# A fused decoder block on one core: x's row scale leaves Q and K, the last output parts come out one at a time, and work is reordered around h's transposes

### What is the reference?

```python
def reference(x, norm_mix, w_in, conv_a_w, q_norm, k_norm, w_out_a, w_out_b, w_o,
              norm_ffn, w_up, ffn_conv_w, ffn_conv_b, w_down):
    xn = rmsnorm(x, norm_mix)                      # eps 1e-6
    z = xn @ w_in                                  # B | C | X | Q | K | V | G_A | G_B, 1024 columns each
    branch_a = (bg * causal_dwconv(cg * xa, conv_a_w)) @ w_out_a
    qh = rmsnorm(heads(q), q_norm)                 # 8 heads of 128
    kh = rmsnorm(heads(k), k_norm)
    o = attention(qh, kh, heads(v))                # causal over the 256 tokens
    branch_b = o @ w_out_b
    merged = sigmoid(ga) * branch_a + sigmoid(gb) * branch_b
    x = x + merged @ w_o                           # this is h
    hn = rmsnorm(x, norm_ffn)
    u = causal_dwconv(hn @ w_up, ffn_conv_w) + ffn_conv_b
    gate, val = u[..., :D_FF], u[..., D_FF:]
    return x + (silu(gate) * val) @ w_down
```

### What does the change do?

- The squares of x come from x itself (token-major, x_tok) with ScalarE's accumulating Square, so VectorE's folds and TensorE's four totalling matmuls leave. x is loaded early, between two units of the stream, in two transfers instead of four.
- Q and K are evicted without the row scale. Their own RMS norm then uses EPS times (mean square + EPS) of the token in the place of EPS, computed by GpSimd and VectorE.
- The broadcast of x's row scale moves from the end of the first section into K's section, and VectorE's normalization of x with it. Two of the loops are written out.
- Head 0's scores come after three of the four gate tiles instead of two.
- Around h's transposes: both halves of the first w_up unit's first half go ahead of the last transpose, the first half of the second unit goes behind it, and the broadcast of h's row scale goes between two half tiles. h's transposes use other PSUM banks. ScalarE and VectorE split the third and fourth unit in another order.
- At the end the parts are closed one at a time. The last part is cut in two pieces of 128x256 in banks of their own; its sum so far is added to h ahead, and its last piece is stored by ScalarE's queue.

```diff
...
@@ -53,6 +53,7 @@
 PAIRS = FT // 2
 HALF = D // 2
 OUT_PARTS = [(t, c) for t in range(TT) for c in range(2)]
+OUT_PIECES = [(t, c * HALF, (c + 1) * HALF) for t, c in OUT_PARTS[:3]] + [(1, HALF, HALF + HALF // 2), (1, HALF + HALF // 2, D)]
 
 
 PC_CONV_A = 0
...
@@ -108,12 +110,11 @@
         gflat = gates[:].rearrange("p a t d -> p (a t d)")
         qflat = qkv[:].rearrange("p s t d -> p (s t d)")
         sq_tmp = gflat[:, 0:1024].rearrange("p (t d) -> p t d", t=TT)
-        xT_cols = qflat[:, 2048 - KT:4096]
+        xT_cols = qflat[:, 4096 - KT:6144]
         nm_first = xT_cols[:, 0:KT]
         xT_feat = xT_cols[:, KT:KT + 2048].rearrange("p (k t) -> p k t", k=KT)
-        xT_sq = gflat[:, 2048:4096].rearrange("p (k t) -> p k t", k=KT)
-        x_sums = xT_sq[:, 0, :]
-        xn_feat = qflat[:, 4096:6144].rearrange("p (k t) -> p k t", k=KT)
+        x_sq = gflat[:, 2048:4096].rearrange("p (t d) -> p t d", t=TT)
+        xn_feat = xT_feat
         u_feat = qflat[:, 0:2048].rearrange("p (k t) -> p k t", k=KT)
         conv_feat = qflat[:, 2048:4096].rearrange("p (k t) -> p k t", k=KT)
         a_feat = qflat[:, 4096:6144].rearrange("p (k t) -> p k t", k=KT)
@@ -133,7 +134,7 @@
         zb = banks[0:4]
         qkT_ps, score_ps, probsT_ps, o_ps = banks[4:8]
         tb = banks[4:8]
-        r_ps = {"x": banks[5], "h": banks[0]}
+        r_ps = {"x": banks[5], "h": banks[2]}
 
 
         def feature_banks(n):
@@ -149,9 +150,11 @@
             return pair[:, :, SEQ:2 * SEQ]
 
         up_pairs = bank_pairs[2:4]
-
-
-        x_landed = [[sem(f"x_landed{t}_{c}") for c in range(2)] for t in range(TT)]
+        h_banks = [banks[4], banks[5], banks[0], banks[1]]
+        piece_banks = banks[0:3] + banks[4:6]
+
+
+        x_landed = [sem(f"x_landed{t}") for t in range(TT)]
         gffn_landed, prm_landed = sem("gffn_landed"), sem("prm_landed")
         raw_landed = [sem(f"raw_landed{s}") for s in range(SLOTS)]
 
...
@@ -241,14 +241,21 @@
                     load_xT(4)
             sp.dma_start(prm[:], params).then_inc(prm_landed, 16)
 
-            with sp.Fori(1, U_FFN // SLOTS) as i:
-                for s in range(SLOTS):
-                    sp.wait_ge(lo_ready, i * SLOTS + (s + 1 - SLOTS))
-                    sp.dma_start(raw[:, s, :], unit_at(i * SLOTS + s)).then_inc(raw_landed[s], 16)
-
-            sp.wait_ge(feat_done, U_OUTB - U_X)
+            def load_unit(i, s):
+                sp.wait_ge(lo_ready, i * SLOTS + (s + 1 - SLOTS))
+                sp.dma_start(raw[:, s, :], unit_at(i * SLOTS + s)).then_inc(raw_landed[s], 16)
+
+            load_unit(1, 0)
+            load_unit(1, 1)
             load_x(0)
             load_x(1)
+            load_unit(1, 2)
+            load_unit(1, 3)
+            with sp.Fori(2, U_FFN // SLOTS) as i:
+                for s in range(SLOTS):
+                    load_unit(i, s)
+
+            sp.wait_ge(feat_done, U_OUTB - U_X)
             sp.dma_start(g_ffn, norm_ffn.to_broadcast([P, D])).then_inc(gffn_landed, 16)
 
 
@@ -264,11 +271,10 @@
             with sp.Fori(3, PAIRS) as j:
                 for n, slot in enumerate((1, 2, 0)):
                     load_ffn(slot, unit_at(j * 3 + (U_FFN - 1 + n)), j * 3 + (U_FFN - 2 + n))
-            for n, (t, c) in enumerate(OUT_PARTS):
-                part = slice(c * HALF, (c + 1) * HALF)
+            for n, (t, a, b) in enumerate(OUT_PIECES[:-1]):
                 sp.wait_ge(out_ready, n + 1)
-                sp.dma_start(out[t * P:(t + 1) * P, part], out_tok[:, t, part]).then_inc(out_stored, 16)
-            sp.wait_ge(out_stored, 16 * len(OUT_PARTS))
+                sp.dma_start(out[t * P:(t + 1) * P, a:b], out_tok[:, t, a:b]).then_inc(out_stored, 16)
+            sp.wait_ge(out_stored, 16 * len(OUT_PIECES))
 
 
         @block.gpsimd
@@ -284,10 +290,11 @@
             pool.affine_select(out=mask[:, 1, :], in_=mask[:, 1, :], compare_op=ALU.is_ge, fill=MASKED, base=0,
                                pattern=[[-1, P]], channel_multiplier=1).then_inc(mask_ready, 1)
             pool.wait_ge(half_ready, 1)
+            pool.wait_ge(x_squared, TT)
+            pool.tensor_scalar(sst[:], ssh[:, :, 0], 1.0 / D, EPS, ALU.mult, ALU.add).then_inc(x_rms_step, 1)
             pool.wait_ge(x_rms_step, 1)
             pool.tensor_tensor(rx[:], sst[:], half[:, 0:TT], ALU.pow).then_inc(x_rms, 1)
-            pool.wait_ge(ssq_ready, 4)
-            pool.tensor_scalar(rqk[:], ssq[:], 1.0 / P, EPS, ALU.mult, ALU.add).then_inc(qk_rms_step, 1)
+            pool.tensor_scalar(eps_x[:], sst[:], EPS, None, ALU.mult).then_inc(eps_ready, 1)
             pool.wait_ge(qk_rms_step, 1)
             pool.tensor_tensor(rqk[:].rearrange("p t s h -> p (t s h)"), rqk[:].rearrange("p t s h -> p (t s h)"),
                                half[:], ALU.pow).then_inc(qk_rms, 1)
...
@@ -355,20 +360,23 @@
                     if s % 2:
                         c = s // 2
                         act.wait_ge(weights_used, i * SLOTS + (s + 1))
-                        if squares and i == 0:
-                            act.wait_ge(x_rms, 1)
                         if not squares and c == 0:
                             act.wait_ge(xn_split, 1)
+                            act.wait_ge(x_rms, 1)
                         for t in range(TT):
-                            done = act.activation(qkv[:, bass.ds(i, 1), t, c * 512:(c + 1) * 512].rearrange("p a d -> p (a d)"),
-                                                  zb[2 * c + t][:], ACT.Copy, scale=rx[:, t:t + 1])
-                            if not squares:
-                                done.then_inc(qkv_copied, 1)
+                            into = qkv[:, i, t, c * 512:(c + 1) * 512]
+                            if squares:
+                                act.activation(into, zb[2 * c + t][:], ACT.Copy)
+                            else:
+                                act.activation(into, zb[2 * c + t][:], ACT.Copy, scale=rx[:, t:t + 1]).then_inc(qkv_copied, 1)
                         if squares:
                             for t in range(TT):
-                                act.activation(sq_tmp[:, t, :], zb[2 * c + t][:], ACT.Square,
-                                               scale=rx[:, t:t + 1]).then_inc(qk_squared, 1)
+                                act.activation(sq_tmp[:, t, :], zb[2 * c + t][:], ACT.Square).then_inc(qk_squared, 1)
                     split_ahead(s, i + 1)
+                    if i == 0 and s == 1:
+                        for t in range(TT):
+                            act.wait_ge(x_landed[t], 16)
+                            act.activation(x_sq[:, t, :], x_tok[:, t, :], ACT.Square, accum_out=ssh[:, t, 0:1]).then_inc(x_squared, 1)
                     if s % 2 and squares:
                         act.wait_ge(ssq_ready, i * 2 + (c + 1))
 
@@ -382,7 +390,6 @@
                                scale=prm[:, PC_KN:PC_KN + 1]).then_inc(qkT_ready, 1)
 
             qkv_section(0, True)
-            act.wait_ge(xn_ready, 1)
             qkv_section(1, True)
             qkv_section(SEC_V, False)
 
@@ -455,7 +462,7 @@
             def hT_hi_part(b):
                 c, t = divmod(b, 2)
                 act.wait_ge(h_turned, b + 1)
-                act.activation(acts[:, 1, 4 * c:4 * c + 4, 0, t * P:(t + 1) * P], tb[b][:].rearrange("p (k t) -> p k t", k=4),
+                act.activation(acts[:, 1, 4 * c:4 * c + 4, 0, t * P:(t + 1) * P], h_banks[b][:].rearrange("p (k t) -> p k t", k=4),
                                ACT.Copy).then_inc(hT_hi, 1)
 
             h_squares(0)
@@ -466,9 +473,9 @@
             h_squares(2)
             hT_hi_part(1)
             hT_hi_part(2)
+            split_hi(2, ffn_landed, 16, U_FFN)
+            h_squares(3)
             hT_hi_part(3)
-            h_squares(3)
-            split_hi(2, ffn_landed, 16, U_FFN)
             split_hi(3, ffn_landed, 16, U_FFN)
 
 
@@ -542,6 +549,9 @@
                 silu(u, j * 4 + 2 * u + 1)
                 act.wait_ge(s_product, j * 2 + u + 1)
                 act.activation(acts[:, 0, 2 + u, 0, :], s_pair[:, u, :], ACT.Copy).then_inc(s_hi, 1)
+            t, a, b = OUT_PIECES[-1]
+            act.wait_ge(out_ready, len(OUT_PIECES))
+            act.dma_start(out[t * P:(t + 1) * P, a:b], out_tok[:, t, a:b]).then_inc(out_stored, 16)
 
 
         @block.vector
@@ -578,23 +588,10 @@
                                          in1=acts[:, 1, k, 0, :].bitcast(F32),
                                          op0=ALU.mult, op1=ALU.subtract).then_inc(xT_ready, 1)
 
-            for k, c in FIRST[0:12]:
+            for k, c in FIRST:
                 if c == 0:
                     xT_lo_part(k)
                 quarter_lo_part(k, c)
-            dve.wait_ge(x_squared, 1)
-            for n, tiles in enumerate((4, 2, 1)):
-                into = xT_sq[:, 0:tiles, :]
-                dve.tensor_tensor(into, into, xT_sq[:, tiles:2 * tiles, :], ALU.add).then_inc(x_summed if tiles == 1 else x_folded, 1)
-                if tiles > 1:
```

(137 more changed lines are left out.)

### Where does the old version spend its time?

The page is one execution under the profiler, slowest core; times in us unless marked ns, Lnnn a source line. Parts: engine busy times, 40 slices in busy tenths (PEclk is TensorE's granted clock), DMA queues, the critical chain, the costliest instruction groups (busy, mean ns, idle before and its releaser), DMA issues.

```text
span 456.9 us, 6405 instructions
## 1 busy us (share of the span) xinstructions
PE 452.3 (99%) x2306; PEld 385.3 (84%) x2306; DVE 345.9 (76%) x470; ACT 255.5 (56%) x313; POOL 11.6 (3%) x19
## 2 busy tenths in 40 slices
PE   8999999999999999999999999999999999999997
PEld 7888888888888888888888888888888888888885
DVE  4789674686764689868567569989988988988874
ACT  6887654746555554355334537667655656655631
POOL 1000130000000000000000030000000000000000
PEclk9999999999999999999999999999999999999999
DMA  8997755425255434456685245246555555556002
GB/s 260 336 333 255 300 184 184 179 98 184 93 184 185 181 134 160 170 185 230 235 323 184 88 184 212 76 185 220 229 184 186 181 189 197 178 194 216 37 1 92
DMA packets 14993, 84.76 MB, mean 186 GB/s; under 512 B 1664, under 2 KB 2048, under 8 KB 5632
## 3 DMA queue, kind: packets, MB, share of 16 engines
q1 hardware_dynamic: 14832, 84.39, 51.3%
q10 hardware_dynamic: 144, 0.14, 0.1%
HBM read 83.47 MB, written 1.05 MB: 185 GB/s over the span
## 4 chain that ended last, share of the span: by engine, by line
PE 93%; DVE 2%; DMA 2%; SPq 1%; ACT 1%; issue 0%
PE bank L908 27%; PE bank L889 15%; PE bank L890 15%; PE bank L891 15%; PE bank L910 14%; DMA raw<-stream 2%; PE bank L958 1%; PE bank L1067 1%; PE bank L999 1%; PE bank L990 1%; PE bank L1015 1%; SPq L230 1%; DVE qkv L882 1%; PE bank L1007 1%; DVE gates L588 0%; SPq L234 0%
## 5 line engine op out<-in xcount | busy, mean ns | idle before, releaser
L552 DVE TENSOR_TENSOR w_lo<-raw,w_hi 128x2048 fp32r<-128x2048 f32 x73 | 166.7, 2289 | 41.0 <-ACT w_hi L310 40.7
L310 ACT ACTIVATE w_hi<-raw 128x2048 fp32r<-128x2048 f32 x73 | 139.1, 1914 | 36.2 <-PE bank L891 32.4
L908 PE MATMUL bank<-acts,w_hi 128*128 128x512 f32 x544 | 136.8, 393 | 0.0
L889 PE MATMUL bank<-w_hi,acts 128*128 128x512 f32 x312 | 123.7, 397 | 0.0
L890 PE MATMUL bank<-w_lo,acts 128*128 128x512 f32 x312 | 121.7, 390 | 0.0
L891 PE MATMUL bank<-w_hi,acts 128*128 128x512 f32 x312 | 121.7, 390 | 0.0
L908 PEld LDWEIGHTS bank<-acts,w_hi 128*128 128x128 f32 x544 | 98.3, 189 | 18.1 <-DVE acts L791 0.2
L910 PEld LDWEIGHTS bank<-acts,w_lo 128*128 128x128 f32 x544 | 74.5, 190 | 5.5
L910 PE MATMUL bank<-acts,w_lo 128*128 128x256 f32 x544 | 76.1, 282 | 0.0
L891 PEld LDWEIGHTS bank<-w_hi,acts 128*128 128x128 f32 x312 | 58.6, 188 | 12.5
L889 PEld LDWEIGHTS bank<-w_hi,acts 128*128 128x128 f32 x312 | 58.7, 188 | 11.2
(11 more groups left out here) (101 smaller groups left out, 295.0 us busy)
## 6 DMA issues: line engine op xcount, KB each, us to landing
raw<-stream SPq DMA_DIRECT2D x73, 1024.0 KB, 4.8
raw<-stream SPq DMA_DIRECT2D x16, 256.0 KB, 7.4
x_tok<-x SPq DMA_DIRECT2D x4, 256.0 KB, 5.8
out<-qkv SPq DMA_DIRECT2D x4, 256.0 KB, 2.1
qkv<-xT SPq DMA_DIRECT2D x3, 256.0 KB, 6.8
qkv<-norm_ffn SPq DMA_DIRECT2D x1, 512.0 KB, 8.2
qkv<-xT ACTq DMA_DIRECT2D x1, 132.0 KB, 3.6
qkv<-xT SPq DMA_DIRECT2D x1, 128.0 KB, 5.6
```

Source lines behind the costliest of these rows:

```text
L310: act.activation(w_hi[:, slot, :], raw[:, slot, :], ACT.Copy).then_inc(hi_ready, 1)
L552: dve.tensor_tensor(w_lo[:, slot, :], raw[:, slot, :], w_hi[:, slot, :].bitcast(F32), ALU.subtract).then_inc(lo_ready, 1)
L889: pe.matmul(out_, st(0), mv(0), start=start, stop=False)
L908: pe.matmul(pair[:, a, :], weight_tile(0, k), operand(k, slice(0, 2 * SEQ)), start=k == 0, stop=False)
```

### How long did it take before?

| | |
|---|---|
| time, median of 3 runs | 458.73 us (457.99 to 459.88) |
| the profiled execution's own time | 458.81 us |
| its span in the profile | 456.9 us |
| granted TensorE clock, all 40 slices | 9 (90% or more of full speed); mean 1.00 |
| PE busy (matmuls) | 452.3 us, 99% |
| PEld busy (weight loads) | 385.3 us, 84% |
| DVE busy | 345.9 us, 76% |
| ACT busy | 255.5 us, 56% |
| POOL busy | 11.6 us, 3% |
| HBM traffic | 185 GB/s over the span |
| chain that ended last | PE 93%, DVE 2%, DMA 2% |

### What happened to the run time?

The kernel needs nearly the same time, 0.22% less.

The changed kernel takes 457.41 us (median of 11 runs, 457.19 to 458.00), the kernel before 458.47 us (11 runs beside it, 457.93 to 459.88). The ratio is 0.9978 with a 95% interval from 0.9970 to 0.9985: 0.22% faster, some 1.0 us. The profiled execution took 457.65 us with a span of 455.9 us, against 456.9 us before.

What follows compares the result with a forecast made beforehand. The prediction took TensorE to bound the kernel everywhere, busy 452.3 of 456.9 us. Its terms, 0.77, 0.5 and 0.4 us, summed to 1.7, of which it kept 1.4, giving 457.3 us, range 456.2 to 458.8 us.

Steps and rivals of the forecast that it cites:

- the high chance of a change within 0.5%: Whole kernel: chance 0.79 of a time within 0.5%, against 0.14 for faster and 0.07 for slower by over 0.5%.
- the one for the sums: First section: the four small totalling matmuls and the wait for a late low part both leave, winning 0.77 us.
- the one for h's order: Around h's last transpose: other products fill the waits for h and for its split, winning 0.5 us.
- the one for the end: End of kernel: shorter last add and matmul and a smaller store, less the cost of narrow matmuls, win 0.4 us.
- TensorE's own order is what counts: Whole kernel: work leaving ScalarE, VectorE or GpSimd is worth only what TensorE waited for it; three places are counted.
- allowance of 0.3 us for one unseen wait: Whole kernel: of the 1.7 us sum only 1.4 is kept, as a new order usually leaves one short wait.
- The early load of x and the later scores of head 0 add no wait: Loads for units 6 and 7, needed over 10 us later, and head 0's scores, still before VectorE is free: no wait.
- The way to the other side: Q's and K's sections: moved row-scale work makes TensorE wait some 3 us for a bank or split, about 461 us.

### Why the sum came out at 1.0 us

The main cause of the measured outcome is that the sums of squares of x left TensorE's first section, the products of Q with its first units. That section shrank by 0.87 us (18.55 to 17.68 us from its fourth group of six matmuls on). With the x part alone (squares taken from x itself, Q and K without the row scale, the broadcast later) the kernel took 457.74 us, 0.20% under the kernel before (interval 0.11 to 0.29%). With all of the change except the x part it took 458.37 us, 0.07% under the kernel before, within the interval of no change. With nothing but the sums left out of the kernel before, the same stretch fell to 17.69 us and the time was 0.25% lower (interval 0.13 to 0.37%). The new end adds about 0.2 us by the traces, and h's new order is worth nothing net; the medians resolve neither.

The forecast of 457.3 us, with a range from 456.2 to 458.8 us, and the high chance of a change within 0.5% held. That the time came within 0.1 us is partly luck. The forecast took 1.4 us off 458.73 us, the median of three runs; beside the changed kernel the kernel before took 458.47 us, and the gain was 1.06 us. Of its three terms the one for the sums was right (0.77 us, measured 0.87), the one for h's order was nearly all lost (0.5, measured 0.05) and the one for the end was twice too large (0.4, measured 0.2).

1. TensorE's own order is what counts, and busy time that leaves other engines is worth only what TensorE waited. Right. ScalarE's Square of the transposed x (1.90 us) and VectorE's three folds (2.41 us) left the first section, 4.3 us of work, and TensorE won 0.87 us. Of the 0.87 us, 0.36 us are TensorE's own totalling matmuls (24.08 to 24.44 us), 0.28 us are the low part that came late (23.50 us, where 22.31 + 0.91 = 23.22 is the pace), and the rest are slower starts right behind them. This division is read from the trace of the kernel before; no run separates its parts.

2. The sums cost TensorE 0.77 us: one group of six matmuls took 2.13 us instead of 1.36 us. Right, slightly short. The next group was 0.10 us long as well (24.44 to 25.90 us for 1.36 us of work), and with it the stretch gives the 0.87 us measured. Reading the pace of a group and then looking for groups that break it was enough; the table of waits had shown no such wait at all, because a matmul's busy time runs to a modelled end that overlaps the next start.

3. h's new order wins 0.5 us. This step failed. Locally it won even more, 0.65 us: the half tiles cover the transpose and the split. (The forecast took 2.88 us for a full tile, which is the one right behind the broadcast; the next ones take 2.79 to 2.80 us, and with 2.79 its own sum leaves 0.70 us and not 0.5.) But 0.60 us of it were given back 12 us later, where the first product with w_down needs the low part of the first hidden tiles from VectorE. In the kernel before that low part was ready at 292.81 us (292.13 + 0.68) and TensorE took it at 293.11 us, 0.30 us later; where TensorE waits for it, in the changed kernel, it takes it 0.15 us after it is ready (292.16 and 292.31 us). So the slack was 0.15 us. Counted from the first half tile of w_up, VectorE had the hidden tiles ready after 23.57 us before and after 23.67 us with the new order: no sooner, while TensorE would have been there 0.65 us sooner. 0.15 less 0.10 us is the 0.05 us that was won.

Why VectorE did not get faster can be read in the trace. Putting the second unit's first half ahead of the first unit's second half also closes the first unit later: its last half tile starts at 276.27 us and it is done at 277.75 us, 9.26 us behind the first half tile, where it was done 6.65 us behind it before (269.24 to 275.89 us). ScalarE's copy of that unit starts at 277.95 us instead of 276.32 us, and VectorE, which joins and scales it, stands idle for 1.64 us. Before, VectorE had a split to do in that time. From then on VectorE is busy with hardly a gap (the longest is 0.32 us) until the hidden tiles are ready at 292.16 us. No run moved the closing of the first unit alone, so its share is argued and not shown. These lines are from the timeline of the changed kernel:

```profile
277.95 0.60 ACT L489 ACTIVATE qkv<-bank 128x512 f32<-128x512 f32 x1 [3.64 <-PE bank L918]
...
278.65 0.69 DVE L819 TENSOR_TENSOR qkv<-bank,qkv 128x512 f32<-128x512 f32 x1 [1.64 <-ACT qkv L489]
...
291.48 0.68 DVE L842 TENSOR_TENSOR acts<-gates,acts 128x512 fp32r<-128x512 f32 x1
```

The forecast looked at the waits that the new order removes and not at the next place where TensorE meets VectorE. Its allowance of 0.3 us for one unseen wait was the right kind of item and half the size: 0.60 us. With h's order put back the wait is gone and the 0.65 us are lost again (23.85 against 23.82 us for the whole stretch). That VectorE's queue sets the wait was shown by moving one of its splits behind the hidden tiles: they were ready 0.48 us sooner, counted from the third w_up unit, and the wait was gone but for 0.12 us over the pace. A change of that kind did not pay, though: the kernel with it took 460.28 us.

4. The end wins 0.4 us. Mis-sized: 0.2 us. From the first product with w_down to the end of the span, three traces with the new end give 163.46 to 163.59 us and four with the old one 163.75 to 163.81 us. Counted were 0.34 us for a shorter last add, 0.1 for a shorter last matmul, 0.1 for a smaller store, less 0.1 for narrow matmuls. The last add, of 128x256, took 0.42 us against 0.68 us for a wide one, so it won 0.26 us; half the columns did not halve it. The shorter last matmul won nothing: from its start to the end of the span it is 3.15 instead of 3.59 us, 0.44 us less, but TensorE reaches it 0.2 us later (160.38 to 160.44 us behind the first product with w_down, against 160.20 to 160.25), because a last narrow matmul starts about 0.1 us nearer to the end of the work than a wide one, which moves time from one side to the other without winning it, and because the twelve narrow ones cost the other 0.1 us, as counted. From the end of the last add to the end of the span it is 2.42 instead of 2.47 us, so the smaller store won 0.05 us where 0.1 was counted. The issues and landings in the changed kernel from 440 us on (tiles, count, KB each, median us to landing):

```profile
out<-qkv SPq DMA_DIRECT2D x3, 256.0 KB, 2.1
out<-qkv SPq DMA_DIRECT2D x1, 128.0 KB, 2.1
out<-qkv ACTq DMA_DIRECT2D x1, 128.0 KB, 2.0
```

Half the bytes land within 0.1 us of the same time, on either queue. The Trainium skill, page "DMA: Bandwidth & Descriptors", section "Latency and other measured facts", says that a DMA has a fixed cost of about 2 us and that the access to HBM is most of it. The trace agrees on the size of the cost, 2.0 to 2.1 us for 128 and 256 KB; where it is spent no run here shows.

5. The early load of x and the later scores of head 0 add no wait. Right: TensorE's table of waits in the changed kernel has only the start (1.0 us, as before) and the hidden tiles (0.4 us), and from the end of the first section to h it takes 240.53 us, against 240.62 before, with the broadcast of the row scale inside both.

6. The way to the other side was a wait for a bank or a split of some 3 us in Q's and K's sections, giving about 461 us. It did not come there. The kernel with one split moved shows such an outcome at another place, 460.28 us: in its profiled execution 1.89 us of waiting and, behind it, eight matmuls in 3.35 us instead of 2.00.

One part stays open. The profiled executions reach the fourth group of the first section between 10.01 and 10.46 us, whatever was changed, and the changed kernel's own was 0.21 us later there than the kernel before. Why is not shown. It is 0.45 us between single traces, so a difference of 0.2 us is read from stretches inside a trace and not from the spans.

### What carries over to other kernels?

When one engine is busy for 99%, measure the pace of its repeated groups and look for the groups that break it; the excess is the most that work on other engines can be worth there. A lead reaches the end only if at every later meeting the other engine comes sooner too or has that much slack. The 0.87 us won in the first section passed the meeting near 292 us whole, because VectorE's work there follows TensorE's and came sooner with it (with the x part alone the hidden tiles were ready at 291.85 us, against 292.81 before). The 0.65 us won at h's transposes did not, because VectorE's queue between there and the meeting was as long as before. So list the next meeting, with the time at which the other engine is ready and the time at which it is needed, and ask whether the new order moves the first of them, before a gain is added to a sum. Interleaving halves of two units fills a wait but closes the first unit later, and whoever consumes it starts later.

### What did the runs show of the hardware?

- In the kernel with one VectorE split moved, a wait of 1.89 us (302.85 to 304.74 us) of an engine that had been busy at a granted clock of 1.00 was followed by a granted clock of 0.82, 0.50 and 0.83 in three stretches of 2 us (304 to 310 us); 0.50 is the lower level, 1.2 GHz. The w_up tile behind the wait took 4.45 us (304.74 to 309.19) where the pace is 2.79, so the clock cost 1.66 us, about as much again as the wait. The ten executions of this kernel fall in two groups, five at a mean granted clock of 0.999 or more (458.98 to 459.97 us) and five at 0.996 (460.60 to 461.68 us), so the drop did not come in each. The Trainium skill, page "TensorE: Matmul & The Clock Gate", Part 1, names these two levels and calls the lower one the state after idleness; the trace agrees, with 0.50 behind the wait. A wait of 0.43 us (changed kernel) left the clock at 1.00.
- Cutting a matmul's moving side from 512 to 256 columns nearly kept the rate: the narrow ones start 0.12 us apart (452.51, 452.63, 452.75), the wide ones 0.23 (452.86, 453.08, 453.31 in the kernel before), so twelve narrow ones took some 0.1 us more than six wide ones. VectorE's add did not keep it: 0.42 us for 128x256, 0.68 us for 128x512.
- The landing of a store to HBM hardly depended on 128 or 256 KB (2.0 to 2.1 us).
